# Norms of the residual stream spread over the stages beside them, and eight modulation blocks moved to a later stage

### What does this kernel compute?

```python
def rms_norm(x, gain=None):
    xf = x.astype(F32)
    y = xf * lax.rsqrt(jnp.mean(xf * xf, axis=-1, keepdims=True) + EPS)
    if gain is not None:
        y = y * gain.astype(F32)
    return y.astype(x.dtype)

def modulate(x, shift, scale):
    return rms_norm(x) * (1 + scale) + shift

for layer in range(DEPTH):
    mod_l = (jax.nn.silu(c) @ w_ada[layer] + b_ada[layer])[:, None, :]
    sh1_l, sc1_l, g1_l, sh2_l, sc2_l, g2_l = jnp.split(mod_l, 6, axis=-1)
    h_l = modulate(x_l, sh1_l, sc1_l)
    ...
    x_l = x_l + g1_l * y_l
    x_l = x_l + g2_l * conv_ffn(modulate(x_l, sh2_l, sc2_l), w_up[layer], ffn_conv_w[layer],
...
```

### Which lines change?

The squares are now taken in the stage before, on ScalarE, as soon as a residual tile has been added; VectorE adds them up over the tiles, and a few matmuls whose moving operand is one column of ones give the sums with the tokens on the partitions. Root and reciprocal are then taken on 128 by 2 or 128 by 4 values, and transposes spread the result over the partitions. The scaling moves into the next stage, tile by tile; where that stage splits its activations, the shift is folded into the split. There TensorE's first two units are interleaved by k. Only the norm ahead of the routing keeps a stage of its own. Modulation blocks 16 to 23 move from the even mixer's projection stage to that of the odd mixer.

```diff
+def square_tile(m, act, k, tokens):
+    act.activation(m.h[:, k, 0:tokens], m.x[:, k, 0:tokens], ACT.Square).then_inc(m.norm_square.sem, 1)
+def load_root_table(m, act):
+    act.activation(m.small[:, 32:33], m.c("eps"), ACT.Sqrt)
+def add_square(m, dve, k, tokens):
+    dve.wait_ge(*m.norm_square.at(k + 1))
+    if k >= 2:
+        dve.wait_ge(*m.square_added.at(k - 1))
+    dve.tensor_tensor(m.h[:, k, 0:tokens], m.h[:, k, 0:tokens], m.h[:, k - 1, 0:tokens], ALU.add)\
+       .then_inc(m.square_added.sem, 1)
+def sum_squares(m, pe, tokens):
+    n = tokens // P
+    pe.matmul(m.bank[7][:, 0:n], m.c("ident"), m.c("zero", 0, n), start=True, stop=False)
+    for k, signal in ((KT - 2, m.square_added.at(KT - 2)), (KT - 1, m.norm_square.at(KT))):
+        pe.wait_ge(*signal)
+        for t in range(n):
+            pe.matmul(m.bank[7][:, t:t + 1], m.h[:, k, t * P:(t + 1) * P], m.c("ones", 0, 1), start=False, stop=False)
+    pe.matmul(m.bank[7][:, 0:n], m.c("ident"), m.c("zero", 0, n), start=False, stop=True)
+def norm_root(m, act, tokens):
+    n = tokens // P
+    act.activation(m.small[:, 24:24 + n], m.bank[7][:, 0:n], ACT.Sqrt, bias=m.c("eps"), scale=1.0 / D)\
+       .then_inc(m.norm_root.sem, 1)
+def norm_inverse(m, dve, tokens):
+    n = tokens // P
+    dve.wait_ge(*m.norm_root.at(1))
+    dve.reciprocal(m.small[:, 28:28 + n], m.small[:, 24:24 + n]).then_inc(m.rstd_ready.sem, 1)
+def norm_spread(m, pe, tokens):
+    pe.wait_ge(*m.rstd_ready.at(1))
+    for t in range(tokens // P):
+        last = pe.transpose(m.bank[6][:, t * P:(t + 1) * P], m.small[:, 28 + t:29 + t].to_broadcast([P, P]), m.c("ident"))
+    last.then_inc(m.rstd_wide.sem, 1)
+def norm_scale(m, dve, k, tokens, gain):
+    for f in range(tokens // TOK):
+        a, b = f * TOK, (f + 1) * TOK
+        last = dve.scalar_tensor_tensor(out=m.h[:, k, a:b], in0=m.x[:, k, a:b], scalar=gain(k, f),
+                                        in1=m.bank[6][:, a:b], op0=ALU.mult, op1=ALU.mult)
+    last.then_inc(m.norm_scaled.sem, 1)
+def norm_high(m, act, s, k, tokens, shift):
+    act.wait_ge(*m.norm_scaled.at(k + 1))
...
+            last = act.activation(s.h_high[:, k, a:b], m.h[:, k, a:b], ACT.Identity, bias=shift(k, f))
+    last.then_inc(m.acts_high.sem, 1)
+def norm_low(m, dve, s, k, tokens, shift):
+    dve.wait_ge(*m.acts_high.at(k + 1))
...
+            last = dve.scalar_tensor_tensor(out=s.h_low[:, k, a:b], in0=m.h[:, k, a:b], scalar=shift(k, f),
+                                            in1=s.h_high[:, k, a:b].bitcast(F32), op0=ALU.add, op1=ALU.subtract)
+    last.then_inc(m.acts_low.sem, 1)
...
 # project_stage
+                if ada[0] == ADA_EVEN:
+                    load_ada(m, sp, ADA_EVEN)
+                    load_ada(m, sp, ADA_EVEN + 1)
+            if norm:                                   # vector
+                norm_inverse(m, dve, norm[0])
+                dve.wait_ge(*m.rstd_wide.at(1))
+                for k in range(KT):
+                    norm_scale(m, dve, k, norm[0], norm[1])
...
 # ffn_stage (wide_ffn_stage and split_stage likewise)
+            def first():
+                pe.wait_ge(*m.weights_low.at(2))
+                for k in range(KT):
+                    pe.wait_ge(*m.acts_low.at(k + 1))
+                    for half, out in enumerate((gate_bank(0), up_bank(0))):
+                        last = s.multiply(pe, out, half, k, s.h_high[:, k, :], s.h_low[:, k, :], k == 0, k == KT - 1)
...
+            sum_squares(m, pe, TOK)                    # last of the tensor program
...
+            norm_root(m, act, TOK)                     # first of the scalar program
...
+            load_root_table(m, act)
             for u in range(ups + 2, units):
                 high(u, 0)
+                if u >= ups + 5 and u % 2:
+                    square((u - ups - 5) // 2)
...
+            norm_inverse(m, dve, TOK)                  # first of the vector program
+            dve.wait_ge(*m.rstd_wide.at(1))
+            norm_scale(m, dve, 0, TOK, gain)
+            norm_scale(m, dve, 1, TOK, gain)
             rolled(dve, FT, body)
...
                 low(2 * j, turns)
                 if j == 0:
+                    low(1, 0)
                     for k in range(KT):
-                        dve.wait_ge(*m.acts_high.at(k + 1))
-                        dve.tensor_tensor(s.h_low[:, k, :], m.h[:, k, t0:t1], s.h_high[:, k, :].bitcast(F32),
-                                          ALU.subtract).then_inc(m.acts_low.sem, 1)
+                        if k < KT - 2:
+                            norm_scale(m, dve, k + 2, TOK, gain)
+                        norm_low(m, dve, s, k, TOK, offset)
...
 # even_mixer, odd_mixer
-                  ada=range(ADA_FIRST, ADA_BLOCKS), aside=load_neighbour_bias)
+                  ada=range(ADA_FIRST, ADA_EVEN), aside=load_neighbour_bias)
...
-    project_stage(m, tiles, [2, 4, 6], m.c("ones64"), 1.0 / HEAD)
+    project_stage(m, tiles, [2, 4, 6], m.c("ones64"), 1.0 / HEAD, ada=range(ADA_EVEN, ADA_BLOCKS),
+                  norm=(TT, gain, shift))
```

More of the change, by code:

```diff
@@ L40 @@
 ADA_FIRST = 4
+ADA_EVEN = 16
 ADA_SLOTS = 8
@@ new lines, in norm_scale, with norm_shift @@
+def norm_scale(m, dve, k, tokens, gain):
[4 more added lines that the diff above has]
+    last.then_inc(m.norm_scaled.sem, 1)
+def norm_shift(m, act, k, tokens, shift):
+    act.wait_ge(*m.norm_scaled.at(k + 1))
+    for f in range(tokens // TOK):
+        hk = m.h[:, k, f * TOK:(f + 1) * TOK]
+        last = act.activation(hk, hk, ACT.Identity, bias=shift(k, f))
+    last.then_inc(m.h_ready.sem, 1)
@@ L342, in _, with norm_advance, norm_stage @@
+def norm_advance(m, shifted):
+    for signal in (m.norm_root, m.rstd_ready, m.rstd_wide):
+        signal.advance(1)
+    m.norm_scaled.advance(KT)
+    m.h_ready.advance(KT if shifted else 0)
+def norm_stage(m, tokens, gain):
+    with m.nc.Block(no_gpsimd_drain=True) as block:
         @block.scalar
         def _(act):
[L344 to L356, removed]
+            norm_root(m, act, tokens)
@@ L358, in _ @@
         @block.tensor
         def _(pe):
[L360 to L363, removed]
+            norm_spread(m, pe, tokens)
         @block.vector
         def _(dve):
-            dve.wait_ge(*m.norm_root.at(1))
-            m.vstep.step(dve, dve.reciprocal(rstd, root))
+            norm_inverse(m, dve, tokens)
@@ L379, in norm_stage, with project_stage @@
-    m.norm_scaled.advance(KT * halves)
-    m.h_ready.advance(KT * halves if shift is not None else 0)
-def project_stage(m, tiles, frees, ones, inv_width, clear=(), ada=(), aside=None):
+                norm_scale(m, dve, k, tokens, gain)
+    norm_advance(m, False)
+def project_stage(m, tiles, frees, ones, inv_width, clear=(), ada=(), aside=None, norm=None):
     nc = m.nc
@@ L429, in _ @@
         def _(pe):
+            if norm:
+                norm_spread(m, pe, norm[0])
             for i in range(n + 3):
@@ L535, in project_stage @@
     m.chunk += len(frees)
+    if norm:
+        norm_advance(m, norm[2])
 class AttentionStep:
@@ L886, in body, with square @@
                 if j == 0:
+                    high(1, 0)
                     for k in range(KT):
-                        act.activation(s.h_high[:, k, :], m.h[:, k, t0:t1], ACT.Copy).then_inc(m.acts_high.sem, 1)
-                if j >= 1 and layer is not None:
+                        norm_high(m, act, s, k, TOK, offset)
+                    return
+                if layer is not None:
                     middle_tap(j - 1, turns)
                 high(2 * j + 1, turns)
+            def square(k):
+                act.wait_ge(*m.down_added.at(k + 1))
+                square_tile(m, act, k, TOK)
+            norm_root(m, act, TOK)
             rolled(act, FT, body)
@@ L1007, in _, with first @@
         def _(pe):
+            def first():
+                pe.wait_ge(*m.weights_low.at(2))
+                for k in range(KT):
+                    pe.wait_ge(*m.acts_low.at(k + 1))
+                    for u, out in enumerate((gate_bank(0), up_bank(0))):
+                        last = s.multiply(pe, out[:, :], u, k, s.h_high[:, k, :], s.h_low[:, k, :], k == 0, k == KT - 1)
+                        if k == KT - 1:
+                            last.then_inc(m.unit_done.sem, 1)
             def up(j):
@@ L1071, in _ @@
                     high(gate_unit(j) + 1, D)
+                    if j == 0:
+                        for k in range(KT):
+                            norm_high(m, act, s, k, TT, offset)
                 silu(first + ET - 2)
@@ L1076, in _ @@
                 silu(first + ET - 1)
+                if half:
+                    load_root_table(m, act)
+                    act.wait_ge(*m.hidden_ready.at(FT))
                 for k in range(2, KT):
                     high(down_unit(half * KT) + k, FE)
+                    if half and k >= 3:
+                        square(k - 3)
+            for k in range(KT - 3, KT):
+                square(k)
         @block.vector
```

(80 more changed lines are left out.)

148 lines of the change are left out of this document (83 added, 65 removed).

### What did one profiled run look like?

How to read it: one execution, slowest core, us unless ns; L and a number is a source line. 1 busy time by engine, 2 the same in 40 slices (tenths; PEclk the granted TensorE clock), 3 DMA queues, 4 the chain that set the end, 5 groups by cost and what they waited for, 6 DMA issues and landing times. The chain is left out here.

```text
span 2433.7 us, 30852 instructions
## 1 busy us (share of the span) xinstructions
PE 2158.2 (89%) x11918; PEld 1720.1 (71%) x11918; DVE 1277.5 (52%) x1938; ACT 936.1 (38%) x1445; POOL 23.9 (1%) x42
## 2 busy tenths in 40 slices
PE   6899899889999978757999878989989799999998
PEld 2344357678888846536999655879979678888886
DVE  2235255355345334345773315556546478888885
ACT  2111047343223120305553114544333167666764
POOL 0300000000000000000000000000000000000000
PEclk8999899999999988878999988999999799999999
DMA  9876300123223222003554230135534168888884
GB/s 371 220 275 242 121 35 1 69 87 123 76 89 121 76 69 104 35 25 114 180 209 147 87 143 18 62 129 189 207 105 156 70 249 300 299 302 298 304 311 179
DMA packets 53079, 377.27 MB, mean 155 GB/s; under 512 B 6448, under 2 KB 9520, under 8 KB 11248
## 3 DMA queue, kind: packets, MB, share of 16 engines
q1 hardware_dynamic: 48272, 367.71, 42.0%
q0 software_dynamic: 2624, 6.04, 1.2%
q10 hardware_dynamic: 2080, 2.10, 0.3%
HBM read 370.84 MB, written 4.98 MB: 154 GB/s over the span
## 5 line engine op out<-in xcount | busy, mean ns | idle before, releaser
L1752 DVE TENSOR_TENSOR own_w_low<-ring,own_w_high 128x1024 fp32r<-128x1024 f32 (+1 forms) x240 | 308.6, 1327 | 53.0 <-ACT own_w_high L1684 52.8
L1684 ACT ACTIVATE own_w_high<-ring 128x1024 fp32r<-128x1024 f32 (+1 forms) x240 | 261.3, 1138 | 99.7 <-DMA ring<-in_down 43.4
L2070 PE MATMUL bank<-h_act,ring 128*128 128x256 f32 (+1 forms) x784 | 247.7, 474 | 28.9 <-PEq L340 11.6
L2070 PEld LDWEIGHTS bank<-h_act,ring 128*128 128x128 f32 x784 | 152.9, 197 | 123.5 <-issue 109.4
L792 PE MATMUL bank<-h_high_ffn,w_high_ffn 128*128 128x256 f32 x704 | 200.8, 285 | 19.1 <-DVE h_low_ffn L942 19.1
L785 DVE TENSOR_TENSOR w_low_ffn<-ring,w_high_ffn 128x1024 fp32r<-128x1024 f32 (+1 forms) x120 | 159.2, 1328 | 79.3 <-ACT w_high_ffn L782 79.3
L793 PE MATMUL bank<-h_low_ffn,w_high_ffn 128*128 128x256 f32 x704 | 200.5, 285 | 0.0
L794 PE MATMUL bank<-h_high_ffn,w_low_ffn 128*128 128x256 f32 x704 | 200.4, 285 | 0.0
L782 ACT ACTIVATE w_high_ffn<-ring 128x1024 fp32r<-128x1024 f32 (+1 forms) x120 | 136.8, 1141 | 153.6 <-PE bank L794 147.8
L493 DVE RECIPROCAL scr<-scr 128x512 f32<-128x512 f32 (+2 forms) x31 | 81.7, 2636 | 171.3 <-ACT scr L476 171.3
L792 PE MATMUL bank<-h_high_wide,w_high_wide 128*128 128x512 f32 x352 | 137.8, 391 | 14.6 <-DVE h_low_wide L1124 14.6
(11 more groups left out here) (346 smaller groups left out, 4404.5 us busy)
## 6 DMA issues: line engine op xcount, KB each, us to landing
ring<-in_up SPq DMA_DIRECT2D x132, 1024.0 KB, 4.9
ring<-in_down SPq DMA_DIRECT2D x48, 1408.0 KB, 6.0
work<-in_ada SPq DMA_DIRECT2D x26, 1024.0 KB, 15.0
ada_more<-in_ada SPq DMA_DIRECT2D x22, 1024.0 KB, 7.8
ring<-in_in_e SPq DMA_DIRECT2D x12, 1024.0 KB, 11.4
ring<-in_in_c SPq DMA_DIRECT2D x12, 1024.0 KB, 4.9
ring<-in_up0a SPq DMA_DIRECT2D x11, 1024.0 KB, 4.8
ring<-in_up0b SPq DMA_DIRECT2D x11, 1024.0 KB, 4.9
```

Of the source, the lines that this page charges most:

```text
L1684: act.activation(s.w_high[:, c % BUFFERS, a * w:(a + 1) * w], m.slot(c)[:, a * w:(a + 1) * w], ACT.Copy)\
L1752: dve.tensor_tensor(s.w_low[:, c % BUFFERS, a * w:(a + 1) * w], m.slot(c)[:, a * w:(a + 1) * w], s.w_high[:, c % BUFFERS, a * w:(a + 1) * ...
L2070: last = pe.matmul(bank[:, 0:tokens], w[:, j * P:(j + 1) * P], m.h[:, j, 0:tokens], start=(j == 0), stop=(j == KT - 1))
```

### How fast was the old version?

| what | value |
|---|---|
| time, median of 3 | 2441.83 us (2438.99 to 2449.17) |
| profiled execution | 2435.45 us, span 2433.7 us |
| TensorE (PE) | 2158.2 us, 89% |
| VectorE (DVE) | 1277.5 us, 52% |
| ScalarE (ACT) | 936.1 us, 38% |
| reciprocals of the projection stages (L493) | 31, 81.7 us |
| weights of the modulation (in_ada) | 48 loads of 1 MB, landing in 15.0 and 7.8 us (medians of the two groups) |
| granted TensorE clock | mean 0.939 |

### What happened to the run time?

Change in run time: -3.0%.

The changed kernel takes 2369.07 us, the median of four runs (2367.37 to 2371.53), against 2442.82 us (2438.99 to 2449.17; the three runs that gave 2441.83 and a fourth): a ratio of 0.9696 with a 95% interval of 0.9673 to 0.9719, or 73.8 us less. The profiled execution took 2371.53 us where that of before took 2435.45, so the two traces together show 64 of the 74 us.

What follows compares the result with a forecast made beforehand. Around each norm the kernel was taken as bound by a serial chain of small steps. Gains of 61 us at the norms and zero to 6 from modulation, less 5 for hops and matmuls, led to 2384 us, range 2358 to 2408.

Steps and rivals of the forecast that it cites:

- 61 us at the norms: At the seven norms, shortening the serial chain gains 61 us, from 6 at routing to 13 before the odd mixer.
- 3 for the modulation: Moving eight modulation blocks from the even to the odd mixer's projections gains zero to 6 us.
- the deduction for new hops: Across the kernel, new hops between engines and added matmuls lose 5 us.
- The two weight splits: Before feed-forward products, both weight halves split first, two times 1.23 us on VectorE; gap falls to about 8 us, not 4.
- Squares and adds in the stage tails: In the stage tails, extra squares and adds of 0.4 to 0.7 us each fit under TensorE's products.
- 3.8 us a block: In the mixers' projections, 16 instructions per modulation block at 85 per 20 us; eight blocks make about 30 us.
- The feared wait for late loads: In the odd stage, 16 MB of unhidden loads delay each block up to 15 us, giving 2470 us; chance of slower 0.02.

### Why was the prediction right, and where its terms were off?

**The main cause.** At seven places TensorE waited for a serial chain over the engines: squares, their sum, a table load, a wide root and reciprocal, scaling, then the split of the activations. The change moved or shrank each link, and the waits fell from 119.6 to 51.9 us, 67.7 us less where the kernel gained 73.8. Putting squares, sums, root and reciprocal back between the stages, with everything else kept, took the kernel from 2369.07 to 2415.74 us; that is the largest part. Scaling in a stage of its own cost 31.0 us. The table load at the root cost 6.6 us by the timed runs, with overlapping intervals, and 8.0 us of longer waits in the trace. The modulation blocks in their old place cost 8.2 us by the timed runs, also with overlapping intervals, and 4.3 us by the trace. Two parts of the change were not undone by themselves: the shift folded into the split, and TensorE's first two units interleaved by tile; what they are worth within the scaling's share is not shown.

**The sum was right in its way, and 15 us short.** The prediction was 2384 us (2358 to 2408), the time is 2369. Its terms (61 us at the norms, 3 for the modulation, less 5) give 2383, 1 us from the stated time. It counted 61 us at the seven norms, against 67.7 in the traces. The four norms ahead of the two 256-token feed-forwards, the sparse mixer and the convolution were set at 8, 7, 8 and 7 us and gave 8.6, 8.1, 8.7 and 8.1; the wide stage 12 and gave 13.5; routing 6 and gave 5.0. The odd mixer was set at 13 and gave 15.7: its first product starts 1.96 us after the first scaling does, although the scaling itself takes 6.4 us either way. Outside the seven stretches the traces show 3.8 us of loss: the two stretches that hold the even and the odd mixer gained 5.2 us together, the sparse mixer lost 2.7, the two 256-token feed-forwards 1.1, and the routed experts, whose code is the same, 5.3.

**The step that missed was the deduction for new hops.** Five us were taken off for more waits between engines and added matmuls. No such extra cost shows: the one-column sums, small root, small reciprocal and transposes lie within the shortened stretches, which had already been counted with them (at the second block's feed-forward norm, 2.20 us from residual tile to root and 0.99 us on to the first scaling). A cost that is part of a gap must not be subtracted again beside it.

**The two weight splits were seen rightly.** The forecast of about 8 us for the gap at the second block's feed-forward, and not 4, rested on both halves of the first weights being split ahead of the activations; it measured 7.26 us, with 2.35 us of those splits in it.

**Squares and adds in the stage tails were free.** The wide stage took 361.0 us before and 360.8 after (first product to last residual pair), with eight squares and six additions of 512 columns now beside its last products; the two feed-forward stages of 256 tokens took 191.8 and now 192.3 to 192.4, and with the squares still in the tails but the wide root put back they took 191.8 and 191.9, so the half us is not theirs.

**The modulation blocks: direction and net right, both sides too large.** The forecast had 3.8 us a block, 30 us moved, from 16 matmul instructions a block at the mean time of a window that also held other work. The even part lost 19.4 us and the odd projections gained 16.0. A block is 24 instructions and not 16, for the fold behind the rows has 8 more, and in these windows one adds 0.12 to 0.13 us and not 0.24: TensorE's busy time changed by 22.6 and 25.1 us, about 3 us a block. The two errors work against each other. The net of 3.4 us lay within the forecast of 0 to 6, and since both sides were missed by more than 10 us, that is in part luck. The even part did lose filler, 3.2 us more idle time on TensorE, and the odd one filled 9.2 us of idle time. The feared wait for late loads, which would have made the kernel slower, did not occur: with 317 GB/s in the odd projections TensorE was idle for 2.7 of 66 us.

**What a link costs depends on what runs beside it.** With the squares alone put back between the stages, in their new form, the kernel took 2416.99 us, 47.9 more, where 30 had been expected: the additions over tiles trail the squares, and the small matmuls take 2.3 us behind them. The old form in the same place is not dearer, at a total of 2415.74 us with the wide root as well. The parts do not add up either. The four disjoint undoings (squares to reciprocal back 46.7, scaling apart 31.0, table load at the root 6.6, modulation back 8.2) give 92.5 us, 19 more than the whole. In the traces the first three lengthen the waits by 43.9, 25.2 and 8.0 us, 77 against 67.7, and these 9.4 us can be placed. The early table load is worth 8.0 us behind the new, short sums, but 2.3 us in the old chain, where the load ran beside the last matmuls of the sum; and scaling in a stage of its own, with two weight splits behind it where one was, is 4.0 us longer than in the kernel before. The other half of the 19 us is not resolved from the timed runs, which spread by up to 13 us within one kernel.

**Ten us that no stretch explains.** The traces differ by 64 us, the medians by 74. The profiled execution of before, 2435.45 us, was shorter than any of the 25 timed ones (2435.80 at the least), and the routed experts took 514.5 us in it, 519.7 in the trace after and 517.0 to 525.3 in those of the six variants. So the one trace of the kernel before has the shortest expert stage of eight. Whether that is chance, or the change makes this stage a little slower, one trace cannot tell; nor is it measured how much of the 10 us it is.

**Tile by tile.** With the scaling handed over tile by tile, the time from first scaling to first product fell from 45.3 to 23.9 us over seven norms, while VectorE's busy time rose from 1277.5 to 1282.0 us. The Trainium skill (Perfetto Trace Analysis, Optimizing Scalar/DVE Operations) says that where Scalar or Vector are not saturated but cause bubbles on other engines, breaking up their instructions can let the work finish sooner. No run here shows that by itself: the scaling was one instruction per 256 columns before as after, and what changed is how early the next engine may start on a tile.

### What carries over to other kernels?

Where two stages meet, list the links of the chain from the last tile written to the first product, and ask of each: can it be done on tiles that were ready earlier, on a smaller shape, or tile by tile beside the products? A reduction that is additive over tiles belongs in the stage that makes the tiles, even in a form that would be slower as a block. When pricing such a change, cut the old and the new gap at the same events and do not charge the new links twice. A link that runs beside another, as the table load did here, is worth only the time by which it holds up the next one, and not its duration.

### What did the runs show of the hardware?

- With the early load left out of the changed kernel, a table load on ScalarE at the root lengthened each of six chains by 1.28 us, its own duration, with the root starting 0.02 us behind it (1099.95 after 1098.65 + 1.28). The Trainium skill (ScalarE: Activation LUTs, What ACT_TABLE_LOAD costs) gives about 1283 ns for the load, which agrees, and about 1380 ns of drain on top. The trace does not show the drain: six loads cost 6.6 us by the runs and 8.0 by the stretches, where an estimate from the page's figures is 16 us.
- VectorE's reciprocal takes 1.75 us on 256 columns and 0.17 us on two, while eight 256-column tiles were scaled in 3.26 us with the reciprocal read from SBUF (before) and in 3.22 us with it read from PSUM (scaling in a stage of its own), 0.4 us a tile; so the reciprocal was worth about four tiles.
- Halving the gap ahead of the second block's feed-forward did not keep TensorE's clock. The first 6.1 us of products behind the gap ran at a mean granted clock of 0.73 before (15.86 us of gap) and 0.62 after (7.26 us), with products of 256 columns 0.21 us apart at the level of 1.2 GHz where they are 0.12 us apart at 2.4 GHz. The two rows, before and then after:

```profile
1143.11:1149.20 6.09, 6.09 (x39) 6.09 (x40) 5.33 (x11) 4.10 (x7) 0.00 (x0) 0.73 0.28 86
```

```profile
1099.89:1106.00 6.11, 6.11 (x34) 6.11 (x35) 5.78 (x13) 3.49 (x7) 0.00 (x0) 0.62 0.52 174
```

- A matmul that moves one column is not cheap in a chain. With the squares in a stage of their own, eight such instructions and two of two columns took 2.3 us (1114.55 to 1116.85) at a granted clock of 0.50, one every 0.21 us, as far apart as products of 256 columns at that level. In the changed kernel, at a granted clock of 1.00, four and two of them took 0.83 us (1093.61 to 1094.44), one every 0.11 us, where products of 256 columns are 0.12 us apart. Sixteen of 256 columns, which did the whole sum in the old form, took 3.72 us at a granted clock of 1.00.
